# Loops of all engines written out as straight programs in a two-network kernel

**Profiler page.** How to read it: one execution, slowest core, us unless ns; L and a number is a source line. 1 busy time by engine, 2 the same in 40 slices (tenths; PEclk the granted TensorE clock), 3 DMA queues, 4 the chain that set the end, 5 groups by cost and what they waited for, 6 DMA issues and landing times.

```text
span 3447.5 us, 55569 instructions
## 1 busy us (share of the span) xinstructions
PE 3270.3 (95%) x21285; PEld 2839.0 (82%) x21285; DVE 1932.4 (56%) x3064; ACT 1370.4 (40%) x2099; POOL 2.0 (0%) x5
## 2 busy tenths in 40 slices
PE   7999899997999989999799999979999999999999
PEld 7998789997998879999688876558888788875898
DVE  4567666556557676556733349964334533355565
ACT  4444444445444434444622233243223322235544
POOL 0000000000000000000000000000000000000000
PEclk8999999998999999999899999989999999999999
DMA  7874435884885433786433332113333233221363
GB/s 231 260 219 143 127 98 167 262 246 136 256 245 176 149 110 126 214 259 193 122 98 98 94 89 62 49 37 99 97 97 95 89 97 95 89 96 39 99 183 110
DMA packets 671161, 478.46 MB, mean 139 GB/s; under 512 B 21487, under 2 KB 670057, under 8 KB 670953
## 3 DMA queue, kind: packets, MB, share of 16 engines
q1 hardware_dynamic: 670953, 475.67, 45.9%
HBM read 474.56 MB, written 1.05 MB: 138 GB/s over the span
## 4 chain that ended last, share of the span: by engine, by line
PE 82%; DVE 8%; DVEq 3%; ACT 3%; issue 2%; DMA 0%; SPq 0%; ACTq 0%
PE ps L504 25%; PE ps L506 24%; PE ps L505 24%; DVE Pp L1319 2%; PE ps L573 2%; DVE wl L1330 2%; DVEq L1773 2%; ACT wh L955 1%; PE ps L904 1%; PE ps L883 1%; PE ps L561 1%; PE ps L583 1%; DVEq L1373 1%; PE ps L894 1%; PE ps L674 0%
## 5 line engine op out<-in xcount | busy, mean ns | idle before, releaser
L1330 DVE TENSOR_TENSOR wl<-raw,wh 128x1024 fp32r<-128x1024 f32 x780 | 951.8, 1223 | 995.2 <-ACT wh L955 993.5
L955 ACT ACTIVATE wh<-raw 128x1024 fp32r<-128x1024 f32 x780 | 817.6, 1056 | 1550.1 <-PE ps L506 1486.0
L504 PE MATMUL ps<-Hh,wh 128*128 128x256 f32 (+1 forms) x4048 | 1313.5, 324 | 34.8 <-DVE Hl L1319 16.3
L505 PE MATMUL ps<-Hl,wh 128*128 128x256 f32 (+1 forms) x4048 | 1291.8, 319 | 0.0
L506 PE MATMUL ps<-Hh,wl 128*128 128x256 f32 (+1 forms) x4048 | 1290.8, 319 | 0.0
L504 PEld LDWEIGHTS ps<-Hh,wh 128*128 128x128 f32 x4048 | 790.0, 195 | 133.1 <-issue 62.8
L505 PEld LDWEIGHTS ps<-Hl,wh 128*128 128x128 f32 x4048 | 790.3, 195 | 50.3 <-issue 2.7
L506 PEld LDWEIGHTS ps<-Hh,wl 128*128 128x128 f32 x4048 | 789.4, 195 | 48.3
L504 PE MATMUL ps<-Fh,wh 128*128 128x256 f32 (+1 forms) x1824 | 583.4, 320 | 9.1 <-DVE Fl L1795 5.8
L505 PE MATMUL ps<-Fl,wh 128*128 128x256 f32 (+1 forms) x1824 | 580.0, 318 | 0.0
L506 PE MATMUL ps<-Fh,wl 128*128 128x256 f32 (+1 forms) x1824 | 579.7, 318 | 0.0
(11 more groups left out here) (265 smaller groups left out, 2025.3 us busy)
## 6 DMA issues: line engine op xcount, KB each, us to landing
raw<-in_ffn_w_in SPq DMA_DIRECT2D x176, 512.0 KB, 6.7
raw<-in_ffn_wi SPq DMA_DIRECT2D x176, 512.0 KB, 4.9
raw<-in_ada_w SPq DMA_DIRECT2D x144, 512.0 KB, 4.5
raw<-in_w_in SPq DMA_DIRECT2D x112, 512.0 KB, 4.4
raw<-in_ffn_w_out SPq DMA_DIRECT2D x64, 512.0 KB, 6.2
raw<-in_ffn_wo SPq DMA_DIRECT2D x64, 512.0 KB, 4.2
raw<-in_ffn_w_out SPq DMA_DIRECT2D x32, 384.0 KB, 5.3
raw<-in_ffn_wo SPq DMA_DIRECT2D x32, 384.0 KB, 3.4
```

The source lines that it names most:

```text
L504: nc.tensor.matmul(o, wh[:, u.par, kc, w], xh(kc), start=(kc == 0), stop=False)
L505: nc.tensor.matmul(o, wh[:, u.par, kc, w], xl(kc), start=False, stop=False)
L955: nc.scalar.activation(tile_of(wh[:, u.par], t), tile_of(raw[:, u.slot], t), ACT.Copy) \
L1330: V.tensor_tensor(tile_of(wl[:, u.par], t), tile_of(raw[:, u.slot], t), tile_of(wh[:, u.par], t).bitcast(F32), ALU.subtract).then_inc(lo_d ...
```

**Starting point.**

| | before |
|---|---|
| median of three runs | 3456.07 us |
| the profiled execution's span | 3447.5 us |
| PE busy | 3270.3 us (95%) |
| DVE busy | 1932.4 us (56%) |
| ACT busy | 1370.4 us (40%) |
| instructions recorded | 55569 |
| instruction queues of DMA (q8 and q14) | 132 and 76 packets, 2.16 and 0.62 MB |
| chain that ended last | PE 82%, DVE 8%, DVEq 3%, ACT 3%, issue 2% |

**Computes.**

```python
def first_block(x, ...):
    for i in range(DEPTH):                       # DEPTH = 2
        x = x + 0.5 * swiglu_ffn(rms_norm(x, ffn1_norm[i]), ffn1_w_in[i], ffn1_w_out[i])
        h = rms_norm(x, mix_norm[i])
        proj = h @ w_in[i]                       # recurrence, attention and gates
...
        x = x + merged @ w_o[i]
        x = x + 0.5 * swiglu_ffn(rms_norm(x, ffn2_norm[i]), ffn2_w_in[i], ffn2_w_out[i])
        gate = jax.nn.sigmoid(rms_norm(x, ple_norm[i]) @ ple_w_gate[i] + ple_b_gate[i])
        x = x + gate * (p[i] @ ple_w_proj[i])
    return rms_norm(x, final_norm)

def second_block(x, c, ctx, ...):
    for i in range(DEPTH):
        m_lat = (jax.nn.silu(c) @ ada_w[i] + ada_b[i])[:, None, :]
...
        x = x + 0.5 * gt1 * swiglu(modulate(x, g1, sh1, sc1), ffn1_wi[i], ffn1_wo[i])
        # then a convolution (layer 0) or an attention (layer 1), and another swiglu
    return rmsnorm(x, final_g)
```

**Change tried.** Both kinds of loop become Python loops, so each iteration is written into each engine's program, with constants in place of registers. The order of the operations and the waits stays.

```diff
         def groups_of(eng, q, k, order, last):
-            with eng.Fori(0, 2) as g:
+            for g in range(2):
                 yield g, [(kind, i, Unit(q + g * (len(order) // 4), k + j)) for j, (kind, i) in enumerate(order)]
             yield 2, [(kind, i, Unit(q, k + 2 * len(order) + j)) for j, (kind, i) in enumerate(last)]
...
-            with sp.Fori(0, DEPTH) as l:
+            for l in range(DEPTH):
...
-            with pe.Fori(0, DEPTH) as l:
+            for l in range(DEPTH):
...
-            with act.Fori(0, DEPTH) as l:
+            for l in range(DEPTH):
...
-                V.tensor_scalar(MOD[:, bass.ds(l, 1), bass.ds(idx * 2, 2), :].rearrange("p l t s -> p (l t) s"),
+                V.tensor_scalar(MOD[:, l, idx * 2:idx * 2 + 2, :],
...
-            with dve.Fori(0, DEPTH) as l:
+            for l in range(DEPTH):
                 q = l * Q_LAYER
-                V.tensor_copy(cur[:], par[:, bass.ds(l, 1), 0:R_LAYER].rearrange("p l f -> p (l f)"))
-                V.tensor_copy(tiny[0:HEADS, 12:13], fb[:, bass.ds(l, 1)])
+                V.tensor_copy(cur[:], par[:, l, 0:R_LAYER])
+                V.tensor_copy(tiny[0:HEADS, 12:13], fb[:, l:l + 1])
```

More of the change, by code:

```diff
@@ L413, in load_ffn @@
                         elif kind == "O":
-                            load_cols(u, w_out, 256 * i, GROUPS[2] if isinstance(g, int) else 8, g * 8, after_a)
+                            load_cols(u, w_out, 256 * i, GROUPS[g], g * 8, after_a)
                         else:
@@ L589, in ffn @@
                 for g, units in groups_of(pe, q, k, order, last):
-                    held = 8 if not isinstance(g, int) else GROUPS[2]
+                    held = GROUPS[g]
                     for j, (kind, i, u) in enumerate(units):
@@ L606, in ffn @@
                             turn_modulation(units[j - 1][2], units[j - 1][1])
-                        if isinstance(g, int) and (kind, i) == ("O", 3):
+                        if g == 2 and (kind, i) == ("O", 3):
                             sums(after, False, n)
-                        if isinstance(g, int) and j == len(units) - 1:
+                        if g == 2 and j == len(units) - 1:
                             sums(after, True, n)
@@ L1013, in ffn @@
                                 .then_inc(tanh_done, 1)
-                        if isinstance(g, int) and (kind, i) == ("O", 3):
+                        if g == 2 and (kind, i) == ("O", 3):
                             squares(after, i, n, u)
-                        if not isinstance(g, int) or j < len(units) - 1:
+                        if g < 2 or j < len(units) - 1:
                             hi(u.later(2), 1, mod)
-                        if isinstance(g, int) and kind == "O" and i < 3:
+                        if g == 2 and kind == "O" and i < 3:
                             squares(after, i, n, u)
@@ L1392, in ffn @@
                             keep_modulation(ada[0], ada_index(ada[1], g, units[j - 2][1]), units[j - 2][1])
-                        if isinstance(g, int) and kind == "O" and i >= 2:
+                        if g == 2 and kind == "O" and i >= 2:
                             add_squares(after, i - 1, n)
```

**Effect.** The edit hardly moved the run time (-0.22%).

| | before | after |
|---|---|---|
| median of 13 runs | 3454.39 us (3449.69 to 3459.61) | 3446.29 us (3444.01 to 3449.43) |
| ratio to before | 1 | 0.9978 (95%: 0.9969 to 0.9986) |
| span of the profiled execution | 3447.5 us | 3446.2 us |
| instructions recorded | 55569 | 50532 |

The straight kernel is 0.22% faster, 7.6 us by the ratio (3454.39 x 0.0022), with an interval of 4.8 to 10.7 us. The two profiled executions differ by 1.3 us only. The profile of before came from one of its quicker executions, and its times scatter over 10 us, so places have to be compared and not spans.

The account below looks back on a forecast made before the run. The prediction took TensorE, busy for 95% of the span, to bound the kernel. It summed 3456.1 - 4.8 (gap) - 1 (register work) = 3450.3 us, range 3444 to 3457 us.

Parts of the forecast that it names:

- The gap of 4.8 us: First to second layer of the first network: written out, the root starts about 0.1 us behind the sums, saving 4.8 us once.
- Whose gap: End of the first layer: VectorE at its back edge from 844.91 us, 5.70 us unexplained, before copying parameters ScalarE's root needs.
- One place only, and no jump of TensorE: Loop ends: TensorE waits at only one, where the first network's first layer ends; 4.8 us goes, once.
- The back edges of the group loops bring nothing: Eight group-loop back edges: no gain; TensorE's weight loads follow at 0.12 us across groups, ScalarE and VectorE have slack.
- Register work of 1 us in norms and attention: Short steps of norms and attention: removed register arithmetic, mostly hidden, gives 1 us; several microseconds more held possible.
- The sum: Whole kernel: 3456.1 us less 4.8 us and 1 us gives 3450.3 us.
- The likeliest outcome: Whole kernel: change within 0.2%, chance 0.55; faster by over 0.2% 0.37, slower by over 0.2% 0.08.
- Late fetch of the longer program, 11.4 us: TensorE or VectorE programs: late fetch stalls 5.7 us at two places, giving 3461.7 us; slower by over 0.2% chance 0.08.

**Why the prediction was right, and what it missed.**

**The main cause.** When the kernel with loops goes from its first layer to its second, VectorE and ScalarE jump back to the start of a long body, and neither executes anything for 5.8 and 5.4 us. The root that opens the next norm needs both, and TensorE, which bounds the kernel, needs the root: it stands still for 5.86 us, and for 1.08 us in the straight kernel. From the sums of squares in front of that root to a fixed product 21 us later the straight kernel is 6.3 us faster, of 7.6 us measured in all: 4.8 us are this standstill, 0.8 us TensorE's own back edge right behind it, 0.7 us its clock. With only VectorE and ScalarE written out, the kernel took 3443.98 us, 0.9972 of before: the whole gain. With seven additions put into the straight kernel at that place, which hold the root back 4.5 us with no loop anywhere, it took 3454.28 us, 1.0004 of before, and the 0.22% was gone, though only 3.8 us of that loss lie at the place itself. So the standstill and its cause are shown; of the total, 1.3 us of the 7.6 are not placed, and are within the measurement's interval (4.8 to 10.7).

**The gap of 4.8 us: right.** The prediction read from the trace that the root would start 0.1 us behind the sums and that 4.8 us would go; it is 0.12 us and 4.78 us.

**Whose gap: half seen.** The prediction followed the chain of waits and named VectorE's back edge only. ScalarE jumped in the same microseconds (845.27 to 850.63 us), hidden in the row that says it waited for VectorE. With ScalarE alone in loops VectorE was free at once and the root still 4.6 us late. The forecast held because the change happens to remove both jumps, which is luck in this step; for VectorE alone it would have failed: with ScalarE alone left in loops the kernel took 3449.96 us, 0.9992 of before.

**One place only, and no jump of TensorE: a small miss.** The prediction saw no other back edge at which TensorE loses time. TensorE's own, at the same end of the layer, is recorded for 3.60 us. Most of that passes while VectorE and ScalarE prepare the second layer's operands, but the first product starts 0.97 us after its low part is ready, and 0.14 us in the straight kernel. With TensorE and the DMA queue's engine alone left in loops it is 1.5 us.

**The back edges of the group loops bring nothing: true of waits, not borne out in the total.** When such a loop jumps back, VectorE or ScalarE issues its next instruction within 0.35 us, and long stretches of TensorE that contain these jumps are equal to 0.01 us. Yet with only the layer loops written out the kernel took 3452.78 us, 0.9990 of before, and with the group loops of VectorE and ScalarE alone left 3450.80 us, 0.9992, where the straight kernel on the same chip took 3444.72 us. The difference between the profiled executions is mostly in where TensorE's clock was low; whether the loops cause that is not shown.

**Register work of 1 us in norms and attention: a guess in the wrong place.** In four stretches at full clock, 195 to 345 us long, the kernels agree to 0.01 us, over some 1,100 removed register instructions of TensorE, VectorE and ScalarE. Register work is seen on TensorE's path where it follows TensorE's layer jump: 0.60 us between the branch and the first product.

**The sum: close, partly by luck.** The prediction left out TensorE's jump (0.8 us with that register work) and the clock (0.7 us: behind the shorter standstill TensorE is back at 2.4 GHz sooner), and put in 1 us that isn't where it said. These nearly cancel: a forecast gain of 5.8 us, 6.3 us found at the place, 7.6 us measured (4.8 to 10.7). The likeliest outcome was said to be a change within 0.2%; it is 0.22%, with an interval from 0.14 to 0.31%.

**Late fetch of the longer program, 11.4 us: did not come.** The straight kernel fetches more code (3.23 MB in 226 packets against 2.78 MB in 208, q8 and q14 together), and none of the four stretches at full clock is longer for it.

**What the jump seems to wait for.** DMA view from 845 to 851.5 us, the kernel before and then the changed kernel run again, which passes the same place then:

```profile
DMA packets 1749, 1.43 MB, mean 221 GB/s; under 512 B 49, under 2 KB 1744, under 8 KB 1744
...
q1 hardware_dynamic: 1744, 1.39, 74.2%
q14 instruction: 5, 0.04, 2.1%
```

```profile
DMA packets 1127, 1.07 MB, mean 164 GB/s; under 512 B 40, under 2 KB 1127, under 8 KB 1127
...
q1 hardware_dynamic: 1127, 1.07, 53.5%
```

With loops, five packets of code are fetched there, three of them before the engines go on at 850.62 us; the first comes at 847.42 us, 2.6 us after VectorE's branch. Straight, none. With VectorE alone in loops the first comes 3.6 us after its branch, with ScalarE alone 4.0 us. Behind TensorE's branch (852.50 us) a packet of the other code queue comes at 853.44 us. The trace doesn't say which engine a packet is for. The Trainium skill says in "Runtime: NRT & Kernel Launch", section "Instruction fetch mechanics", that a taken branch to code outside the pages at hand "forces a DMA fetch of the target page before execution can continue", while code in sequence is fetched ahead. This case's trace agrees on both points as far as it goes: 5.8 us for the layer's back edge with code packets behind it, and no gap in the straight program. The short group loops, whose jumps take up to 0.35 us, fit it too: a pass through one is 129 recorded instructions on VectorE and 103 on ScalarE, and a pass through the layer 1,448 and 1,038. The layer's jump took VectorE and ScalarE 3.8 to 6.5 us in four traces with loops. The weight loads in flight at that time (74% of the DMA engines' time) may make it longer; no run isolates that. Nor does any run change the code fetch alone, so that it is what the jump waits for is argued and not shown.

**What to carry to other kernels.**

Look at a loop's long back edge where all engines come together: one without slack in front of the bounding engine costs nearly its full length, here about 5 us, and one beside covered work costs only what sticks out, 0.8 us for TensorE's of 3.6 us. Write out the loop on every engine that the next step needs, since jumps at the same time overlap and freeing one brings little or nothing. A short loop at which no engine waits isn't thereby free: kernels that kept theirs were 6 to 9 us slower, for a reason that stays open. Judge a gain of 0.2% by its place in the trace and by many runs: the same place in two traces agrees to 0.1 us, where whole executions scatter over 10 us.

**What was not expected of the hardware.**

The same program does the same work at another granted clock from one execution to the next. The unchanged straight kernel ran from 3442.11 to 3455.06 us in twelve runs on one chip. Against its own earlier profile, the second one is 2.8 us shorter from 806.1 to 844.0 us and 1.3 us shorter from 3236.1 to 3252.1 us, with the low clock (1.2 GHz) falling elsewhere. Single places differ by up to 4.2 us between the kernels' profiled executions, and what such a place costs depends on whether the low clock falls ahead of a wait, which takes the delay up, or behind it. Against that, the gap at the end of the first layer cost 0.7 us of clock beyond the time in which TensorE stood still.
